# Weights, sub-keys and column vectors laid out on the host in one run per partition, sub-keys already turned

**Trace summary.** The page is one execution under the profiler, slowest core; times in us unless marked ns, Lnnn a source line. Parts: engine busy times, 40 slices in busy tenths (PEclk is TensorE's granted clock), DMA queues, the critical chain, the costliest instruction groups (busy, mean ns, idle before and its releaser), DMA issues.

```text
span 1813.3 us, 17504 instructions
## 1 busy us (share of the span) xinstructions
PE 1396.6 (77%) x4249; PEld 730.4 (40%) x4249; DVE 1262.5 (70%) x3059; ACT 326.4 (18%) x980; POOL 1140.8 (63%) x1036
## 2 busy tenths in 40 slices
PE   6999964888778899999788676767676667776666
PEld 3466743544333455555444232323232323232222
DVE  1102329898678899998839778787877777877763
ACT  3002312131122223323202111111111111111002
POOL 0000016687767567777737777777777777777773
PEclk9999885998999889999989888888898889888788
DMA  8724029899999999999998999999999999999996
GB/s 255 183 72 148 1 88 385 295 375 380 405 404 405 365 346 384 399 396 379 394 344 323 384 372 390 377 388 373 407 388 371 388 377 387 407 374 371 356 371 260
DMA packets 215707, 610.42 MB, mean 337 GB/s; under 512 B 29024, under 2 KB 78345, under 8 KB 215478
## 3 DMA queue, kind: packets, MB, share of 16 engines
q0 software_dynamic: 147456, 536.94, 77.3%
q1 hardware_dynamic: 68150, 72.40, 12.2%
HBM read 606.61 MB, written 6.06 MB: 338 GB/s over the span
## 4 chain that ended last, share of the span: by engine, by line
PE 28%; DVE 25%; DMA 22%; issue 18%; POOL 6%; ACT 1%; DVEq 0%; POOLq 0%; SPq 0%; ACTq 0%
DMA arena<-in_peer_v,eidx 15%; PE bank L1144 10%; DVE arena L1489 7%; PE bank L894 6%; POOL arena L607 6%; DVE arena L1495 3%; DMA arena<-in_peer_u,eidx 3%; PE bank L997 3%; PE bank L892 2%; DMA arena<-in_w_out 2%; PE bank L1042 1%; DMA arena<-in_peer_sub_keys 1%; PE bank L946 1%; DVE arena L1276 1%; DVE arena L1333 1%
## 5 line engine op out<-in xcount | busy, mean ns | idle before, releaser
L1144 PE MATMUL bank<-arena 128*128 128x512 f32 x1536 | 840.0, 688 | 298.7 <-DMA arena<-in_peer_v,eidx 201.3
L607 POOL DMA_INDIRECT arena<-in_peer_u,eidx x512 | 561.4, 1097 | 445.1 <-DVE eidx L1391 262.7
L1489 DVE CUSTOM_DVE_ANT_0 arena<-arena 128x1024 f32<-128x1024 f32 x512 | 620.0, 1227 | 179.3 <-DMA arena<-in_peer_u,eidx 159.6
L607 POOL DMA_INDIRECT arena<-in_peer_v,eidx x512 | 577.9, 1129 | 209.4 <-issue 135.4
L1144 PEld LDWEIGHTS bank<-arena 128*128 128x128 f32 x1536 | 312.1, 218 | 722.7 <-issue 626.2
L661 ACT ACTIVATE arena<-bank 128x256 f32<-128x256 f32 (+6 forms) x198 | 83.6, 431 | 757.3 <-PE bank L1055 214.8
L1495 DVE SCALAR_TENSOR_TENSOR arena<-arena,wgt 128x1024 f32<-128x1024 f32 x128 | 164.4, 1284 | 18.9 <-DMA arena<-in_peer_v,eidx 17.5
L1042 PEld LDWEIGHTS bank<-arena 128*128 128x128 f32 x768 | 131.5, 221 | 51.4 <-issue 46.6
L1042 PE MATMUL bank<-arena 128*128 128x128 f32 (+1 forms) x768 | 150.0, 343 | 0.0
L825 ACT ACTIVATE arena<-arena,wgt 128x128 f32<-128x128 f32 x384 | 115.7, 387 | 21.9 <-DVE wgt L1515 21.9
L894 PE MATMUL bank<-arena 128*128 128x512 f32 x256 | 110.4, 593 | 1.1 <-ACT arena L683 1.1
(11 more groups left out here) (143 smaller groups left out, 947.1 us busy)
## 6 DMA issues: line engine op xcount, KB each, us to landing
arena<-in_peer_w_q SPq DMA_DIRECT2D x24, 1024.0 KB
arena<-in_w_out SPq DMA_DIRECT2D x2, 4096.0 KB, 25.9
arena<-in_peer_u,eidx POOLq DMA_INDIRECT x512, 7.2
arena<-in_peer_v,eidx POOLq DMA_INDIRECT x512, 7.1
arena<-in_w_in SPq DMA_DIRECT2D x7, 1024.0 KB, 5.4
arena<-in_w_out SPq DMA_DIRECT2D x8, 512.0 KB, 10.1
bias_copies<-bias_rows SPq DMA_DIRECT2D x1, 3840.0 KB
arena<-in_peer_sub_keys SPq DMA_DIRECT2D x24, 128.0 KB
```

The costliest lines, as they stand in the source:

```text
L607: g.indirect_dma_start(ring[:, j % RING, :], None, table, bass.IndirectOffsetOnAxis(eidx[:, slot, j:j + 1], 0)).then_inc(sems[j % RING], 16)
L1144: ins = mm(ps[c][:, :], diag[:, pe_rows(j), :], v_ring[:, j % RING, c * 512:(c + 1) * 512], start=j == 0, stop=j == TOPK - 2)
L1489: v.tensor_tensor_reduce(r, r, hx_of(t), 1.0, 0.0, ALU.mult, ALU.add, hdot[:, slot % 2, j:j + 1]).then_inc(s_dot, 1)
```

**Starting point.**

| quantity | value |
|---|---|
| time, median of 3 runs | 1824.85 us (1823.04 to 1833.87) |
| the profiled execution's own time | 1815.08 us |
| its span in the trace | 1813.3 us |
| TensorE matmul (PE) busy | 1396.6 us, 77% |
| VectorE (DVE) busy | 1262.5 us, 70% |
| GpSimd (POOL) busy | 1140.8 us, 63% |
| ScalarE (ACT) busy | 326.4 us, 18% |
| moved by DMA | 610.42 MB in 215,707 packets, 337 GB/s |

**Reference program.**

```python
def reference(x, w_in, w_out, ...):
    h = rms_norm(x, norm_mix_g)
    dq, dk, dv, nq, kc, vc, ... = jnp.split(h @ w_in, SPLIT_IDX, axis=-1)
    o_diff = diff_attention(...)          # 4 heads
    o_nsa = nsa_attention(...)            # 8 heads
    x = x + jnp.concatenate([o_diff, o_nsa], axis=-1) @ w_out
    x = x + peer_ffn(rms_norm(x, norm_ffn_g), peer_w_q, peer_sub_keys, peer_u, peer_v)
    return rms_norm(x, final_norm_g)

def chunk(xc):                            # peer_ffn, 128 tokens at a time
    q = (xc @ w_q).reshape(PEER_CHUNK, PEER_HEADS, 2, PEER_DKEY // 2)
    s = jnp.einsum('chpk,hpnk->chpn', q, sub_keys)
    sv, si = lax.top_k(s, PEER_TOPK)
    ...                                   # 16 best sums of two lists -> e, gate
    h = jax.nn.gelu(jnp.einsum('cd,chkd->chk', xc, u[e]))
    return jnp.einsum('chk,chkd->cd', gate * h, v[e])
```

**Modification.** The host rearranges four sets of inputs. Each piece of `w_in`, and each head's `wq`, becomes one contiguous run for each partition (8 KB for 256 columns; before, eight runs of 1 KB or smaller). The 41 column vectors are packed as columns and loaded as such, so that TensorE's turn of them and VectorE's copy go. The sub-keys are stored turned, 1 KB for each partition, and loaded into the buffer that the scores read, so that TensorE's turns and ScalarE's copy go. That buffer is free only when the scores that read it are done, so a head's load now waits for the scores of the head before (of both tiles, where tiles 2 and 3 share a head) and not for its query.

```diff
--- before.py
+++ after.py
@@ -160,15 +160,13 @@
-        rows = at(16.5, P)
         cols = at(17, 41)
...
         wq = at(24, KD, 256)
-        sk_raw = at(32, 2, P)
-        sk_T = at(33, 2, P)
+        sk_T = at(32, 2, P)
@@ -297,10 +294,7 @@
-        w_in = A["w_in"][0].rearrange("(k p) n -> p k n", p=P)
         wo_d = A["w_out"][0].rearrange("(k p) n -> p k n", p=P)
-        wq_d = A["peer_w_q"][0].rearrange("(k p) n -> p k n", p=P)
-        sk_d = A["peer_sub_keys"][0].rearrange("h s n k -> h n s k")
@@ -345,7 +333,7 @@
         def piece_ready(q):
-            return sum(16 * len(pieces[r][1]) for r in range(q % 3, q + 1, 3))
+            return 16 * (q // 3 + 1)
@@ -481,10 +469,7 @@
                 load(x[:, t, :], x_d[t], s_x[t])
-            load(rows[0:8, :], A["norm_mix_g"][0].rearrange("(a n) -> a n", n=P), s_const)
-            load(rows[8:24, :], A["cmp_pos_k"][0].rearrange("(a l) d -> a (l d)", l=2), s_const)
-            load(rows[24:40, :], A["cmp_pos_v"][0].rearrange("(a l) d -> a (l d)", l=2), s_const)
-            load(rows[40:41, :], A["diff_subln_g"], s_const)
+            load(cols, A["columns"], s_const)
@@ -508,8 +493,8 @@
-                for o, c, n in parts:
-                    load(piece_buf(q)[:, :, o:o + n], w_in[:, :, c:c + n], s_wb[q % 3])
+                load(piece_buf(q), A["w_in"][:, piece_at[q]:piece_at[q] + KD * n].rearrange("p (k n) -> p k n", k=KD),
+                     s_wb[q % 3])
@@ -528,8 +513,8 @@
             def load_head(k):
-                load(wq, wq_d[:, :, bass.ts(k % PH, 256)], s_wq)
-                load(sk_raw, sk_d[k % PH], s_wq)
+                load(wq, A["peer_w_q"][k % PH].rearrange("p (k n) -> p k n", k=KD), s_wq)
+                load(sk_T, A["peer_sub_keys"][k % PH].rearrange("p (a n) -> p a n", a=2), s_wq)
@@ -568,7 +553,7 @@
                 elif kind == HEAD:
-                    sy.wait_ge(s_qT_ps, k)
+                    sy.wait_ge(s_sc_ps, k if k <= GU else GU + 2 * (k - GU))
                     load_head(k)
@@ -677,7 +662,7 @@
-            act.wait_ge(s_cols, 1)
+            act.wait_ge(s_const, 48)
@@ -728,8 +713,6 @@
             def head(k, w):
 
-                act.wait_ge(s_skT_ps, k + 1)
-                copy(sk_T, ps[3][:, 256:512].rearrange("p (a n) -> p a n", a=2), 1.0).then_inc(s_skT, 1)
                 act.wait_ge(s_qT_ps, k + 1)
@@ -865,9 +848,8 @@
-            pe.wait_ge(s_const, 96)
+            pe.wait_ge(s_const, 48)
             pe.wait_ge(s_tab, 1)
-            transpose(ps[7][:, 0:41], rows[0:41, :], ident[0:41, 0:41]).then_inc(s_cols_ps, 1)
@@ -1025,14 +1007,9 @@
-            def head_start(k, scored):
+            def head_start(k):
 
                 pe.wait_ge(s_wq, k * 32 + 32)
-                if scored is not None:
-                    pe.wait_ge(s_sc, scored)
-                for c in range(2):
-                    ins = transpose(ps[3][:, 256 + c * P:256 + (c + 1) * P], sk_raw[:, c, :], ident)
-                ins.then_inc(s_skT_ps, 1)
@@ -1046,9 +1023,8 @@
             def scores(n, slot, k, w):
                 if w == P or slot % 2 == 0:
-                    pe.wait_ge(s_skT, k + 1)
                     pe.wait_ge(s_qT, k + 1)
-                else:
+                if not (isinstance(n, int) and n == 0):
                     pe.wait_ge(s_sc, n)
@@ -1193,9 +1169,8 @@
-            dve.wait_ge(s_cols_ps, 1)
-            link(v.tensor_copy(cols[:, 0:40], ps[7][:, 0:40]))
-            v.tensor_scalar(cols[:, 40:41], ps[7][:, 40:41], 1.0 - LAMBDA_INIT, None, ALU.mult).then_inc(s_cols, 1)
+            dve.wait_ge(s_const, 48)
+            v.tensor_scalar(cols[:, 40:41], cols[:, 40:41], 1.0 - LAMBDA_INIT, None, ALU.mult).then_inc(s_cols, 1)
@@ -1576,9 +1551,34 @@
+def packed(inputs):
+
+    import numpy as np
+
+    w_in, wq = np.asarray(inputs["w_in"])[0], np.asarray(inputs["peer_w_q"])[0]
+    keys = np.asarray(inputs["peer_sub_keys"])[0]
+    rows = w_in.reshape(KD, P, -1).transpose(1, 0, 2)
+    strips = [np.concatenate([rows[:, :, c:c + n] for c, n in parts], axis=2).reshape(P, -1) for _, parts in PIECES]
+    columns = [np.asarray(inputs[name])[0].reshape(-1, P).T
+               for name in ("norm_mix_g", "cmp_pos_k", "cmp_pos_v", "diff_subln_g")]
+    out = {"w_in": np.concatenate(strips, axis=1),
+           "columns": np.concatenate(columns, axis=1),
+           "peer_w_q": wq.reshape(KD, P, PH, 2 * P).transpose(2, 1, 0, 3).reshape(PH, P, -1),
+           "peer_sub_keys": keys.transpose(0, 3, 1, 2).reshape(PH, P, -1)}
+    return {name: np.ascontiguousarray(a) for name, a in out.items()}
```

More of the change, by code:

```diff
@@ L268, in build_layer @@
         s_ht_ps, s_ht = sem("s_ht_ps"), sem("s_ht")
-        s_cols_ps, s_cols = sem("s_cols_ps"), sem("s_cols")
+        s_cols = sem("s_cols")
         s_pj, s_evA, s_evV = sem("s_pj"), sem("s_evA"), sem("s_evV")
@@ L282, in build_layer @@
         s_hx, s_hxT_ps, s_hxT = sem("s_hx"), sem("s_hxT_ps"), sem("s_hxT")
-        s_skT_ps, s_skT = sem("s_skT_ps"), sem("s_skT")
         s_q0_ps, s_q0 = sem("s_q0_ps"), sem("s_q0")
@@ L310, in build_layer @@
                       "nq0": (nqT, 0, SCALE), "nq1": (nqT, 2, SCALE)}
[L311 to L318, removed]
+        pieces = [(name, sum(n for _, n in parts)) for name, parts in PIECES]
+        piece_at = [KD * sum(n for _, n in pieces[:q]) for q in range(len(pieces))]
         jobs, values = [], []
@@ L496, in skewed @@
                                [[N_BIAS * BIAS_L - 1, P], [BIAS_L, heads], [1, keys]])
-            for q, (name, parts) in enumerate(pieces):
+            for q, (name, n) in enumerate(pieces):
                 if q >= 3:
@@ L890, in project @@
                 if name in ("vv", "dv0", "dv1"):
-                    n = sum(z for _, _, z in pieces[q][1])
+                    n = pieces[q][1]
                     ins = mm(b[:, 0:n], hT[:, k, c * P:(c + 1) * P], w[:, k, 0:n], start=st, stop=en)
@@ L1059, in early_head @@
             def early_head(k):
-                head_start(k, k if k else None)
+                head_start(k)
                 for part in range(KD):
@@ L1152, in unit @@
                 if start_head:
-                    head_start(k, n + 2)
+                    head_start(k)
                 for j in range(TOPK):
@@ L1576, in _ @@
             last_norm(NT - 1, NT)
-INPUTS = ["x", "w_in", "w_out", "norm_mix_g", "norm_ffn_g", "final_norm_g", "rel_bias", "diff_lq1", "diff_lk1",
-          "diff_lq2", "diff_lk2", "diff_subln_g", "cmp_pos_k", "cmp_pos_v", "cmp_w1_k", "cmp_w2_k", "cmp_w1_v",
-          "cmp_w2_v", "peer_w_q", "peer_sub_keys", "peer_u", "peer_v"]
+PIECES = [("kvc", [(C_KC, 256)]),
+          ("dq0", [(C_DQ, 256)]), ("dq1", [(C_DQ + 256, 256)]),
+          ("dk0", [(C_DK, 256)]), ("dk1", [(C_DK + 256, 256)]),
+          ("nq0", [(C_NQ + 64 * (a + GROUP * b), 64) for a in (0, 1) for b in (0, 1)]),
+          ("nq1", [(C_NQ + 64 * (a + 2 + GROUP * b), 64) for a in (0, 1) for b in (0, 1)]),
+          ("kk", [(C_KS, 128), (C_KW, 128)]),
+          ("vv", [(C_VS, 128), (C_VW, 128), (C_NG, 3 * NH)]),
+          ("dv0", [(C_DV, 256)]), ("dv1", [(C_DV + 256, 256)])]
+PLAIN = ["x", "w_out", "norm_ffn_g", "final_norm_g", "rel_bias", "diff_lq1", "diff_lk1", "diff_lq2", "diff_lk2",
+         "cmp_w1_k", "cmp_w2_k", "cmp_w1_v", "cmp_w2_v", "peer_u", "peer_v"]
+def packed(inputs):
[11 more added lines that the diff above has]
+    return {name: np.ascontiguousarray(a) for name, a in out.items()}
 def bucket_onehot():
@@ L1610 @@
     arrays, A = {}, {}
-    for name in INPUTS + ["bucket_onehot"]:
-        a = bucket_onehot() if name == "bucket_onehot" else np.ascontiguousarray(inputs[name])
+    laid = packed(inputs)
+    laid["bucket_onehot"] = bucket_onehot()
+    laid.update((name, np.ascontiguousarray(inputs[name])) for name in PLAIN)
+    for name, a in laid.items():
         arrays[f"in_{name}"] = a
```

**After the run.** The edit hardly moved the run time (-0.36%).

| | before | after |
|---|---|---|
| time, median of 20 runs each | 1825.72 us (1811.47 to 1834.16) | 1818.93 us (1811.51 to 1825.18) |
| ratio | 1 | 0.9964, 95% interval 0.9946 to 0.9982 |
| profiled execution's own time, span | 1815.08 us, 1813.3 us | 1814.38 us, 1812.6 us |
| DMA packets | 215,707 | 171,977 |

The change makes the kernel 0.36% faster, 6.8 us by the medians. 21 us were forecast. Single executions of one kernel lie up to 23 us apart, so the two profiled spans, 0.7 us apart, say nothing of the gain; waits at one place can be compared.

A forecast was written before the change was run, and what follows sets the result against it. The prediction took the 16 DMA engines to bound the expert part. Its terms of 8, 10 and 3 us sum to 21 us off 1824.85 us, for a forecast of 1804 us, range 1783 to 1826.

The forecast's parts named there:

- What bounds the expert part: From about 265 us on, where expert rows are gathered: the 16 DMA engines are what is nearly full.
- The first term: Head loads beside the gathers: longer runs free an estimated 14 us of all 16 engines; 8 us counted.
- The second term: TensorE's nine waits for sub-keys, 30.3 us: loads in 8 KB runs land well ahead; 10 us counted.
- The third term: Start and first heads: fewer small loads, no column turn before first matmuls, no sub-key transposes; an estimated 3 us.
- The feared way to a slower time: Last two tiles: seven later-released loads take about 20 us, TensorE waits up to 5.8 us each, gathers stop; about 1850 us.

**Why the forecast direction held and its size did not.**

The main cause, stated outright: the gain is that 4 MB of `w_out` for the last two tiles land sooner after their issue, because the head weights queued just ahead of them come in 128 runs of 8 KB instead of 1,024 runs of 1 KB. In the kernel before, with that one head's weights alone in long runs, the load of `w_out` took 28.0 us from issue to landing instead of 35.2, TensorE's wait for it fell from 10.9 to 0.9 us, GpSimd's stop behind it from 14.9 to 5.3 us, and the kernel took 1816.54 us against 1823.85, ratio 0.9952 (0.9928 to 0.9975). With that one head alone put back in the changed kernel the load took 37.4 us, the wait was 11.8 us, and no gain was left that can be measured, 1828.63 against 1823.85 us, ratio 1.001 (0.9981 to 1.0039). The full change measured 0.9964 (0.9946 to 0.9982).

The forecast was 21 us, made of three terms; the direction held, and 6.8 us were measured. That the direction held was in good part luck: the gain came through a wait that none of the three terms named, and without that one head's long runs the rest of the change, which was to bring nearly all of the 21 us, brought nothing that can be measured.

- **What bounds the expert part.** The prediction said that the DMA engines do, since their slices stand at 9 from the eighth to the end (the eighth and the 22nd are 8 and the last is 6, which changes nothing in the argument). This is the step that failed first. With every row of `v` cut to half, 134 MB less, the one run took 1823.35 us, no less than before. GpSimd's gathers, the 0.3 us between them and its stops fill the span of the changed kernel, so the full engines look like a consequence of its pace; a faster GpSimd was not tried.
- **The first term, 8 us for engine time set free.** The engine time did come free, 23.6 us over the whole queue, but it was not what was waited for, and no run shows the 8 us. Leaving out 24.1 MB of head weights altogether, which at the 375 GB/s of the expert part are 64 us, made the changed kernel 13 to 14 us faster, and a part of those are waits.
- **The second term, 10 us for TensorE's nine waits for sub-keys.** The mechanism held, as 30.3 us of waits became 13.2, but it was mis-sized. With head loads let go five places later, TensorE's waits rose by 154 us and the time by 13 to 19 us, so 8 to 12% count, and the 17 us are worth an estimated 1.4 to 2.1 us. One head's load of 20.47 us on the chain did not mean that its removal returns that time.
- **The third term, 3 us at the start.** The first gather did start earlier, at 263.7 instead of 265.0 us, but the load of a head may now start only after the scores of the head before, and this took the lead back: head 2's load was issued at 264.78 instead of 263.03 us, TensorE's wait for head 2 rose from 4.7 to 8.2 us, and the tanh of units 0 and 1 (ScalarE takes one for each unit, which dates them) came at 309.53 and 362.65 us, against 308.57 and 362.62.
- **What was left out.** The wait of 10.9 us for `w_out` stood in the list of waits before the change, one line among many, and the prediction spoke only of the loads that the diff names. It is the one that counts: with that one head in long runs `w_out` landed 7.2 us sooner after its issue and the time fell by 7.3 us. The traces show how: VectorE stands at the addition of that product, 12.1 us before the change and 3.9 us after it, and takes no dot products, and GpSimd's next gather waits for one. That TensorE's other waits cost a tenth only because filled buffers cover them fits the runs, but was not tried by itself. The sub-keys of the head ahead of `w_out` were waited for 5.8 us just ahead of the product in the kernel before, and that wait went too; but when `w_out` alone was made late, by 2,048 short packets queued behind that head's load, it took 19.1 us longer to land, there was no wait for the head's sub-keys, and the unit with the product took 21.5 us longer.
- **The feared way to a slower time** was that in the last two tiles seven head loads, which may now start only a whole unit later, would come late. It did not come: no wait for sub-keys is left after the second unit. The loads land a median 8.1 us (weights) and 9.7 us (sub-keys) after their issue, and the time that is left is enough. With all heads but one in the old layout those medians were 13.2 and 18.3 us.
- **An open end.** From the tanh of unit 9 to that of unit 12, ahead of the product, three traces with the change (itself, and twice with one later head's weights back in short runs) take 139 to 142 us, and three of the kernel before (itself, and twice with one later head's weights in long runs) 135 to 138. So the change costs some 4 us there; why was not tried.

In the kernel before, the same bytes in 896 packets fewer on the one queue let the load behind them land 7.2 us sooner after its issue, while the gathers of the other queue ran beside it. The Trainium skill says, under the title "DMA: Bandwidth & Descriptors", section "Queues, rings and completion order", that each DMA engine goes round its queues and switches at packet boundaries. The trace agrees with that as far as it can show. The runs of 1 KB held up what was queued behind them. The same page of the Trainium skill gives, in its section "Specifications", 512 B as the smallest transfer that runs at line rate. By that row 1 KB would be long enough, so for a queue that shares its engines with another the measurement decides.

**What to carry to other kernels.**

Ask of a quicker transfer not only who waits for it, but also what is queued behind it: the load that gained most here was untouched by the diff. Before engine time set free is counted, take bytes away and see whether the time moves; in the expert part a busy share of 0.98 fell to 0.86 here with no time won. Price a wait by what it stops: here a load landing 7.2 us sooner, ahead of a product that halts the engine which frees the gathers' buffers, was worth 7.3 us, and TensorE's other waits were worth about a tenth of their length.

**What was not expected of the hardware.**

In this kernel a short packet costs the queue behind it far more than it costs the engines. The change's 43,730 packets fewer freed 23.6 us of 16 engines, 8.6 ns of one engine for each. Yet 896 packets ahead of `w_out`, 56 for each engine if they spread evenly, delayed it by 7.2 us in the kernel before and by 9.1 us in the changed one, 0.13 and 0.16 us for each. And 2,048 packets of 64 bytes ahead of it, 128 for each engine, delayed it by 19.1 us (47.4 against 28.3), 0.15 us for each. The size of the packet, 1 KB or 64 bytes, hardly shows in that delay. By the queue rows of the kernel before, the mean packet of the gathers' queue takes an engine an estimated 0.15 us (77.3% of 16 engines' 1813.3 us over 147,456 packets). So the delay is about one packet of the gathers for each packet that stood ahead; that the two queues take turns in this way fits the three numbers and was not tried by itself.
